# Expert weights of a MoE loop fetched as 2 MB transfers, 16 KB in one piece per partition

## The chip, the cores and the metric

The kernel runs on one core of a Trainium2 chip. The metric is the device time of one execution in microseconds (us). TensorE (PE) multiplies, ScalarE (ACT) and VectorE (DVE) do elementwise work, GpSimd (POOL) does a little, and SyncE (SP) issues nearly all transfers from HBM.

## What is computed

One layer of a chunk-causal encoder over 256 tokens of width 2048: projections, two kinds of attention, gates and a layer norm; then a mixture of 16 experts (each token goes to two), a gated input embedding and a second layer norm. All data are float32. The part that matters here is the mixture:

```python
xt = x.reshape(T, D)                        # T = 256, D = 2048
combine = grouped_top2_combine(xt, w_router, b_router)
moe = jnp.zeros_like(xt)
for e in range(N_EXPERTS):                  # 16
    he = jax.nn.silu(xt @ w1[i, e]) * (xt @ w3[i, e])      # w1, w3: 2048 x 1024
    moe = moe + combine[:, e:e + 1] * (he @ w2[i, e])      # w2: 1024 x 2048
ple = jax.nn.sigmoid(x @ w_ple_gate[i]) * (p[i] @ w_ple[i])
x = layer_norm(ALPHA * x + moe.reshape(B, S, D) + ple, ln2_g[i], ln2_b[i])
```

## The kernel before

The experts are taken two at a time, eight pairs. A pair's weights are 48 MB, fetched as 48 chunks of 1 MB: 16 of w1, 16 of w3 and 16 of w2, the two experts taking turns. The first pair (`FIRST`) is written out by hand, with the matmuls of the input embedding's gate (`ple_gate`, L740) between its steps. The other seven run in a hardware loop, one iteration per pair.

A chunk lives in one of twelve slots of 1 MB (8 KB per partition): six of `ring`, and six that earlier stages no longer use (part of `QKT`, `VB`, two in `XH` and two in `XL`). In the loop SP runs `pair_loads`: for each chunk it waits until TensorE has used the chunk that had the slot (the semaphore `weights_used`), and issues the transfer (L396). A chunk of w1 or w3 is 256 rows of 4 KB and row `k * 128 + p` goes to partition `p`, so each partition receives two pieces of 4 KB. A chunk of w2 is 128 rows of 8 KB, one piece per partition.

On TensorE an iteration is: eight steps `up` on w1 and eight on w3 (L979, two chunks each, one per expert, the two experts side by side in the array's columns); `turn_hidden` (L1002), which transposes the hidden values once DVE has multiplied them (L1394) and copied (L1396, with ACT); then eight steps `down` on w2 (L992). After the first `down` stands `gather` for the next pair (L954), which picks the tokens of the two experts out of `X` and turns them: its stationary operand is `X[:, t, P*k:P*k+P]`, 128 neighbouring columns, and the moving one is a one-hot matrix. The first `gather` of all stands before the first pair. During the first eight steps of an iteration `spread` (L1019) adds the pair before to the sum. Each `up` and `down` waits for its two chunks and adds 2 to `weights_used` at its end, which frees two slots.

Of the kernel before, what the change touches and what calls it, by code (L numbers as in the profile page):

```python
# [14 lines left out]
P = 128  # L15
SEQ, D, FF, PLE = 256, 2048, 1024, 256
CHUNK, HD, HA, KVA, HB = 64, 64, 16, 2, 16
# [8 lines left out]
TT = SEQ // P  # L26
KT = D // P
PANEL = 512
# [11 lines left out]
RING = 6  # L40
RING_LOOP = 12
# [12 lines left out]
K_MOE = K_PG + PG_AHEAD  # L54
W1C = 8
PAIR = 2 * 3 * W1C
UPS = 2 * W1C
K_LOOP = K_PG + PAIR + N_PG
# [23 lines left out]
SLOT_OF = slot_order()  # L82
# [11 lines left out]
def first_at(u):  # L94

    return 2 * u + max(0, u - PG_AHEAD)
# [36 lines left out]
def build(nc, x, p, w_in, w_pa, w_pb, w_o, attn_sinks, relb_table, ln1_g, ln1_b, w_router, b_router,  # L133
          w1, w3, w2, w_ple, w_ple_gate, ln2_g, ln2_b, t5_table, square, bucket, out):
    with ExitStack() as ctx:
        def sb(name, shape, dt=F32):
            return ctx.enter_context(nc.sbuf_tensor(name, shape, dt))
# [10 lines left out]
        ring = sb("ring", [P, RING, CW])  # L148
        X = sb("X", [P, TT, D])
        XH, XH32 = sb_pair("XH", [P, KT, SEQ], F32R, F32)  # L150
        XL, XL32 = sb_pair("XL", [P, KT, SEQ], F32R, F32)
        WH, WH32 = sb_pair("WH", [P, UBUF, UNIT], F32R, F32)
        WL, WL32 = sb_pair("WL", [P, UBUF, UNIT], F32R, F32)
        biasB = sb("biasB", [P, HB, SEQ])
        QKT = sb("QKT", [P, 24, SEQ])
        KA = sb("KA", [P, KVA, SEQ])
        VA = sb("VA", [P, TT, KVA * HD])
        VB = sb("VB", [P, TT, HB * HD])
        gates = sb("gates", [P, 2, KT, SEQ])
        S = sb("S", [P, 2, 2, SEQ])  # L160
        PT = sb("PT", [P, 2, 4, P])
        ident = sb("ident", [P, P])
# [19 lines left out]
        acc = biasB[:, :, :].rearrange("q h k -> q (h k)").rearrange("q (t d) -> q t d", t=TT)  # L182
        ple = QKT[:, 0:16, :].rearrange("q a b -> q (a b)").rearrange("q (t d) -> q t d", t=TT)
        WR = S[:, 1, 0, :].rearrange("q (k e) -> q k e", e=NE)
# [17 lines left out]
        HS = gates[:, 1, 0:4, :].rearrange("q a b -> q (a b)")  # L202
        HT = gates[:, 1, 4:8, :].rearrange("q a b -> q (a b)").rearrange("q (k s) -> q k s", k=FF // P)
        CT = gates[:, 1, 13, :]
        OH = gates[:, 1, 14, :].rearrange("q (t e s) -> q t e s", t=TT, e=2)
# [14 lines left out]
        PS = ctx.enter_context(nc.psum_tensor("PS", [P, 8, 512], F32))  # L220
        B_LOGIT, B_PT, B_Y = 4, 6, 7
        B_H1, B_H3, B_Y4 = 0, 2, 4
# [4 lines left out]
        weights_in = [sem(f"weights_in{s}") for s in range(RING_LOOP)]  # L227
        weights_used = sem("weights_used")
# [61 lines left out]
        def wide(a):  # L290
            return a.rearrange("q a b -> q (a b)")

        slot_at = [ring[:, s, :] for s in range(RING)]
        slot_at += [wide(QKT[:, 16:24, :]), wide(VB[:, :, :])]
        slot_at += [wide(XH32[:, 0:8, :]), wide(XH32[:, 8:16, :]), wide(XL32[:, 0:8, :]), wide(XL32[:, 8:16, :])]
# [4 lines left out]
        def slot_kn(k, n):  # L300
            return slot(k).rearrange("q (k n) -> q k n", n=n)


        @block.sync
        def _(sp):
# [30 lines left out]
            for h in range(2):  # L336
                c = slice(h * (D // 2), (h + 1) * (D // 2))
# [12 lines left out]
            k = K_Q  # L350
# [21 lines left out]
            def expert_chunk(pair, c):  # L372

                m, q, e = c // (2 * W1C), c // 2 % W1C, c % 2
                expert = bass.ds(pair * 2 + e, 1)
                if m < 2:
                    return (w1, w3)[m][0][expert, 2 * P * q:2 * P * (q + 1), :].rearrange("e (k p) n -> p (e k) n", p=P), FF
                return w2[0][expert, P * q:P * (q + 1), :].rearrange("e (k p) n -> p (e k) n", p=P), D

            for n in range(PG_AHEAD):  # L380
                ple_gate_load(K_PG + n, n)
            k, n = K_MOE, PG_AHEAD
            for c in range(PAIR):
                load(k, *expert_chunk(0, c))
                k += 1
                if c % 2 == 1 and PG_AHEAD <= c // 2 < UPS:
                    ple_gate_load(k, n)
                    k, n = k + 1, n + 1
            assert k == K_LOOP and n == N_PG

            def pair_loads(pair, i):

                for c in range(PAIR):
                    src, width = expert_chunk(pair, c)
                    sp.wait_ge(weights_used, i * PAIR + (PAIR + c - RING_LOOP + 1))
                    sp.dma_start(slot_kn(K_LOOP + c, width), src).then_inc(weights_in[SLOT_OF[K_LOOP + c]], 16)  # L396

            with sp.Fori(0, NPAIR - 1) as i:
                pair_loads(i + 1, i)
# [59 lines left out]
        def _(act):  # L459
# [79 lines left out]
            for s in range(32):  # L539
# [11 lines left out]
                if s >= 30:  # L551
                    act.wait_ge(y_ready, 16)
                    act.wait_ge(units_used, 4 * (K_M - 33 + s))
                    operand_hi(QKT, s - 30)
            pt_copy(31)
# [3 lines left out]
            for g in range(2, 4):  # L559
                operand_hi(QKT, g)  # L560

# [138 lines left out]
        def _(pe):  # L700
# [57 lines left out]
            for n in range(4 * K_KVA, 4 * K_Q):  # L758
                pe.wait_ge(lo_ready, n + 1)
                unit(n)  # L760
                for h in range(2):
                    k = 2 * n + h
                    for v in range(2):
                        c = UNIT // 2 * h + P * v
                        for i, (a, b) in enumerate(parts([W[:, n % UBUF, c:c + P] for W in (WH, WL)], [A[:, k, :] for A in (XH, XL)])):
                            mm = pe.matmul(PS[:, 2 * P_KVA + v, 0:SEQ], a, b, start=(k == 0 and i == 0), stop=(k == KT - 1 and i == 2))  # L766
# [4 lines left out]
            for a in range(3):  # L771
                n = min(P, REL_TABLE - P * a)
                mm = pe.matmul(PS[0:HB, B_LOGIT + 1, P * (3 - a) - n:P * (3 - a)], relt[0:n, a, :], flip[0:n, P - n:P],
                               start=True, stop=True)
# [51 lines left out]
            for t in range(TT):  # L826
                mm = pe.transpose(PS[:, B_PT, P * t:P * t + P], VAT[:, P * t:P * t + P], ident[:, :])
# [5 lines left out]
            for s in range(34):  # L833
# [10 lines left out]
                if s < 32:  # L844
                    j, c = s // 4, s % 4
# [16 lines left out]
            for k in range(2):  # L862
                for t in range(TT):
                    mm = pe.transpose(PS[:, B_PT, P * (2 * k + t):P * (2 * k + t) + P], pnat[:, t, P * k:P * k + P], ident[:, :])
# [12 lines left out]
            for c in range(N_PLE):  # L877
                for q in range(4):
                    n = 4 * (K_PLE + c) + q
                    k, b = q // 2, 4 * c + 2 * (q % 2)  # L880
# [3 lines left out]
                    for t in range(TT):  # L884
                        w = [W[:, n % UBUF, :] for W in (WH, WL)]
                        x_ = [A[:, KT - 2 + k, P * t:P * t + P] for A in (XH, XL)]
                        for i, (a, m) in enumerate(parts(x_, w)):
                            mm = pe.matmul(PS[:, b + t, :], a, m, start=(k == 0 and i == 0), stop=(k == 1 and i == 2),  # L888
                                           skip_group_check=True)
# [27 lines left out]
            mm = router(7)  # L917
# [3 lines left out]
            for t in range(TT):  # L921
                mm = pe.transpose(PS[:, B_LOGIT, SEQ + 2 * NE * t:SEQ + 2 * NE * (t + 1)], RL[:, P * t:P * t + P], ident[0:2 * NE, 0:2 * NE])
# [25 lines left out]
            def gather(it, ahead):  # L948

                pe.wait_ge(onehot_ready, it(1, ahead + 1))  # L950
                o = PS[:, 0:4, :].rearrange("q a (k s) -> q (a k) s", s=2 * SLOTS)
                for k in range(KT):
                    for t in range(TT):
                        mm = pe.matmul(o[:, k, :], X[:, t, P * k:P * k + P], OH[:, t, :, :].rearrange("q e s -> q (e s)"),  # L954
                                       start=(k % 4 == 0 and t == 0), stop=(t == TT - 1), skip_group_check=True)
                    if k % 8 == 7:
                        mm.then_inc(gathered, 1)

            def pair_slot(it, first, later):

                return K_MOE + first if it is FIRST else K_LOOP + later

            def pair_arrived(it, first, later):
                k = pair_slot(it, first, later)
                if it is FIRST:
                    arrived(k)
                else:
                    pe.wait_ge(weights_in[SLOT_OF[k]], it(PAIR // RING_LOOP * 16, landing(k) - PAIR // RING_LOOP * 16))

            def up(it, m, c):  # L970


                for e in range(2):
                    pair_arrived(it, first_at(W1C * m + c) + e, 2 * (W1C * m + c) + e)
                for q in range(2):
                    for f in range(2):
                        for e in range(2):
                            k = pair_slot(it, first_at(W1C * m + c) + e, 2 * (W1C * m + c) + e)
                            mm = pe.matmul(PS[SLOTS * e:SLOTS * e + SLOTS, (B_H1, B_H3)[m] + f, :],  # L979
                                           XG[:, 2 * c + q, SLOTS * e:SLOTS * e + SLOTS],  # L980
                                           slot_kn(k, FF)[:, q, PANEL * f:PANEL * f + PANEL],
                                           start=(c == 0 and q == 0), stop=(c == W1C - 1 and q == 1), skip_group_check=True)
                mm.then_inc(weights_used, 2)

            def down(it, c):

                for e in range(2):
                    pair_arrived(it, first_at(UPS) + 2 * c + e, 2 * UPS + 2 * c + e)
                for j in range(NP_):
                    for e in range(2):  # L990
                        k = pair_slot(it, first_at(UPS) + 2 * c + e, 2 * UPS + 2 * c + e)
                        mm = pe.matmul(PS[SLOTS * e:SLOTS * e + SLOTS, B_Y4 + j, :], HT[:, c, SLOTS * e:SLOTS * e + SLOTS],  # L992
                                       slot(k)[:, PANEL * j:PANEL * j + PANEL],
                                       start=(c == 0), stop=(c == W1C - 1), skip_group_check=True)
                mm.then_inc(weights_used, 2)

            def turn_hidden(it):

                for f in range(2):
                    pe.wait_ge(h_ready, it(2, f + 1))  # L1000
                    for b in range(4):
                        mm = pe.transpose(PS[:, B_H1 + f, P * b:P * b + P], HS[:, PANEL * f + P * b:PANEL * f + P * b + P], ident[:, :])  # L1002
                    mm.then_inc(ht_ps, 1)

            def spread_matrix(it):
# [442 lines left out]
```

## Time and profile before

| | |
|---|---|
| median of 3 runs | 1749.88 us (1749.03 to 1751.75) |
| the profiled execution | 1752.07 us |
| its span, first to last instruction | 1749.9 us |
| PE, DVE, ACT busy | 90%, 32%, 25% of the span |
| mean granted TensorE clock | 0.985 of full speed |
| moved from and to HBM | 540.54 MB |

The profile is one execution. The busy shares mix stages with different limits, so the rows below come from single stretches: the seven loop iterations lie between about 860 and 1722 us, and each takes 121.7 us. The granted clock is a share of 2.4 GHz; 0.5 is its lower level, 1.2 GHz.

### The profile page before, as it was taken

To read this page: it belongs to the slowest core of one execution; us is meant where nothing else is said; L and a number is where in the kernel's file an instruction comes from. 1 tells how busy PE (TensorE), PEld (TensorE's weight loads), DVE (VectorE), ACT (ScalarE), POOL (GpSimd) and SP (SyncE) were. 2 spreads that over 40 slices of the span, in tenths; PEclk is the share of its full clock that TensorE was granted. 3 is DMA by queue.
4 is the path that set the end of the run, shared out by engine and by line. 5 is a ranking of instruction groups with operands and counts; after the bars stand their busy time and mean duration, and the time that the engine had idled before them with its cause. 6 is when DMAs were issued, how large, how long until landed. Compare 5 with 4: busy or idle time off the path is not lost.

```text
span 1749.9 us, 22481 instructions
## 1 busy us (share of the span) xinstructions
PE 1581.6 (90%) x8954; PEld 994.0 (57%) x8954; DVE 566.5 (32%) x982; ACT 438.7 (25%) x785; POOL 86.2 (5%) x83
## 2 busy tenths in 40 slices
PE   7999999999999988999997988978879979879885
PEld 7999899999899866665423323324224324233241
DVE  4555566655566675333110001001101100110014
ACT  4444455555555453332100000000000000000001
POOL 1100033222000010000000000000000000000001
PEclk9999999999999998999999999999999999999997
DMA  8755644544655542988999999999999999999993
GB/s 303 258 189 173 193 149 141 191 145 145 228 198 185 192 144 70 366 337 339 418 409 415 415 410 418 412 409 420 410 410 420 410 414 417 410 416 414 410 419 133
DMA packets 156697, 540.54 MB, mean 309 GB/s; under 512 B 11296, under 2 KB 14048, under 8 KB 139488
## 3 DMA queue, kind: packets, MB, share of 16 engines
q1 hardware_dynamic: 155056, 533.36, 79.5%
q0 software_dynamic: 1152, 4.24, 0.7%
q10 hardware_dynamic: 432, 2.16, 0.3%
q8 instruction: 38, 0.62, 0.1%
q14 instruction: 19, 0.16, 0.0%
HBM read 537.58 MB, written 2.15 MB: 308 GB/s over the span
## 4 chain that ended last, share of the span: by engine, by line
PE 61%; DMA 23%; SPq 10%; DVE 3%; issue 2%; ACT 1%; POOL 0%; DVEq 0%; ACTq 0%
PE PS L727 24%; DMA ring<-in_w 15%; PE PS L740 12%; PE PS L992 10%; SPq L396 10%; DMA XL_too<-in_w 7%; PE PS L979 6%; PE PS L954 4%; PE PS L800 1%; PE PS L821 1%; PE PS L811 1%; PE PS L766 1%; PE PS L1002 1%; PE PS L749 0%; PE PS L888 0%
## 5 line engine op out<-in xcount | busy, mean ns | idle before, releaser
L1083 DVE TENSOR_TENSOR WL<-ring,WH 128x512 fp32r<-128x512 f32 x416 | 289.9, 704 | 265.8 <-ACT WH L472 262.1
L472 ACT CAST WH<-ring 128x512 fp32r<-128x512 f32 x416 | 255.4, 620 | 309.0 <-PE PS L727 168.0
L727 PE MATMUL PS<-XH,WH 128*128 128x256 f32 x1152 | 330.7, 287 | 1.6 <-DVE S L1108 1.6
L727 PE MATMUL PS<-XL,WH 128*128 128x256 f32 x1152 | 327.1, 284 | 0.0
L727 PE MATMUL PS<-XH,WL 128*128 128x256 f32 x1152 | 326.8, 284 | 0.0
L979 PE MATMUL PS<-ring,gates 128*64 128x512 f32 x976 | 229.9, 597 | 42.1 <-DMA ring<-in_w 42.1
L727 PEld LDWEIGHTS PS<-XH,WH 128*128 128x128 f32 x1152 | 222.0, 193 | 7.4 <-issue 4.7
L727 PEld LDWEIGHTS PS<-XL,WH 128*128 128x128 f32 x1152 | 222.2, 193 | 0.0
L727 PEld LDWEIGHTS PS<-XH,WL 128*128 128x128 f32 x1152 | 222.2, 193 | 0.0
L979 PEld LDWEIGHTS PS<-ring,gates 128*64 128x64 f32 x976 | 76.5, 136 | 182.6 <-issue 182.5
L992 PE MATMUL PS<-ring,gates 128*64 128x512 f32 x640 | 149.5, 612 | 11.0 <-DVE gates L1396 8.4
L740 PE MATMUL PS<-WH,XH 128*128 128x512 f32 x320 | 127.2, 397 | 0.9 <-DVE WL L1083 0.9
L740 PE MATMUL PS<-WL,XH 128*128 128x512 f32 x320 | 125.3, 392 | 0.0
L740 PE MATMUL PS<-WH,XL 128*128 128x512 f32 x320 | 125.2, 391 | 0.0
L1376 DVE TENSOR_TENSOR biasB<-PS,biasB 128x512 f32<-128x512 f32 x64 | 44.1, 689 | 248.2 <-PE PS L1019 248.2
L979 PE MATMUL PS<-QKT,gates 128*64 128x512 f32 x200 | 90.5, 595 | 20.3 <-DMA VB<-in_w 20.3
L992 PEld LDWEIGHTS PS<-ring,gates 128*64 128x64 f32 x640 | 47.9, 140 | 98.6 <-issue 96.6
L1394 DVE TENSOR_TENSOR gates<-PS,gates 128x512 f32<-128x512 f32 x16 | 10.3, 686 | 277.4 <-PE PS L979 277.4
L979 PE MATMUL PS<-XL_too,gates 128*64 128x512 f32 x336 | 76.7, 597 | 22.9 <-DMA XL_too<-in_w 22.9
L979 PE MATMUL PS<-VB,gates 128*64 128x512 f32 x200 | 91.1, 598 | 0.0
L979 PE MATMUL PS<-XH_too,gates 128*64 128x512 f32 x336 | 76.7, 597 | 15.6 <-DMA XH_too<-in_w 15.6
L438 POOL TENSOR_SCALAR S<-S,rden 128x128 f32<-128x128 f32 (+1 forms) x64 | 62.7, 990 | 326.4 <-DVE rden L1151 326.4
(194 smaller groups left out, 1348.2 us busy)
## 6 DMA issues: line engine op xcount, KB each, us to landing
ring<-in_w SPq DMA_DIRECT2D x202, 1024.0 KB, 18.6
ring<-in_w_in SPq DMA_DIRECT2D x66, 1024.0 KB, 5.2
XH_too<-in_w SPq DMA_DIRECT2D x58, 1024.0 KB, 18.7
XL_too<-in_w SPq DMA_DIRECT2D x58, 1024.0 KB, 18.5
QKT<-in_w SPq DMA_DIRECT2D x33, 1024.0 KB, 18.2
VB<-in_w SPq DMA_DIRECT2D x33, 1024.0 KB, 18.9
ring<-in_w_o SPq DMA_DIRECT2D x12, 1024.0 KB, 5.0
ring<-in_w_ple_gate SPq DMA_DIRECT2D x12, 1024.0 KB, 5.0
```

What stands on the lines that cost most here:

```text
L396: sp.dma_start(slot_kn(K_LOOP + c, width), src).then_inc(weights_in[SLOT_OF[K_LOOP + c]], 16)
L438: last = pool.tensor_scalar(S[:, s % 2, sub, 0:kt * P], S[:, s % 2, sub, 0:kt * P], rden[:, s % 2, sub:sub + 1], None, ALU.mult)
L472: act.copy(WH[:, n % UBUF, :], slot(k)[:, UNIT * q:UNIT * q + UNIT]).then_inc(wh_ready, 1)
L727: mm = pe.matmul(o[:, m, :], a, b, start=(first and q == 0 and m % 2 == 0 and i == 0), stop=(last and q == 3 and i == 2), skip_group_check ...
L740: mm = pe.matmul(ps[:, t, :], a, b, start=(first and q == 0 and i == 0), stop=(last and q == 3 and i == 2), skip_group_check=True)
L766: mm = pe.matmul(PS[:, 2 * P_KVA + v, 0:SEQ], a, b, start=(k == 0 and i == 0), stop=(k == KT - 1 and i == 2))
L800: mm = pe.matmul(PS[:, B_LOGIT + sub, 0:keys], QKT[h, 8 * br + i, P * t:P * t + P], rhs, start=True, stop=True)
L954: mm = pe.matmul(o[:, k, :], X[:, t, P * k:P * k + P], OH[:, t, :, :].rearrange("q e s -> q (e s)"), start=(k % 4 == 0 and t == 0), stop=( ...
L979: mm = pe.matmul(PS[SLOTS * e:SLOTS * e + SLOTS, (B_H1, B_H3)[m] + f, :], XG[:, 2 * c + q, SLOTS * e:SLOTS * e + SLOTS], slot_kn(k, FF)[:, ...
L992: mm = pe.matmul(PS[SLOTS * e:SLOTS * e + SLOTS, B_Y4 + j, :], HT[:, c, SLOTS * e:SLOTS * e + SLOTS], slot(k)[:, PANEL * j:PANEL * j + PANEL],
L1083: dve.tensor_tensor(WL[:, n % UBUF, :], slot(k)[:, UNIT * q:UNIT * q + UNIT], WH[:, n % UBUF, :].bitcast(F32), ALU.subtract).then_inc(wl_r ...
L1376: dve.tensor_tensor(a, PS[:, B_Y4 + j, :], a, ALU.add).then_inc(acc_written, 1)
```

## The change

Chunks are paired: two neighbouring slots take one transfer of 2 MB, which carries 16 KB of one expert to each partition in one piece. For that a block of 512 rows of w1 or w3 is laid out with rows `4p` to `4p + 3` on partition `p`, and a block of 256 rows of w2 with rows `2p` and `2p + 1`. `QKT` and `VB` become one tensor, so that their slots are neighbours. SP waits once for four chunks and then issues two transfers, one per expert. The first pair keeps its 1 MB transfers, now with one piece of 8 KB per partition. As the rows of a weight block are in another order, so must be the other operand: `gather` takes every fourth column of 512, and the transposes of `turn_hidden` every second column of 256.

```diff
-        QKT = sb("QKT", [P, 24, SEQ])
-        VB = sb("VB", [P, TT, HB * HD])
+        QKV = sb("QKV", [P, 24 * SEQ + TT * HB * HD])
+        QKT = QKV[:, 0:24 * SEQ].rearrange("q (a b) -> q a b", b=SEQ)
+        VB = QKV[:, 24 * SEQ:].rearrange("q (t d) -> q t d", t=TT)
...
+        def two_slots(k):
+            s = SLOT_OF[k]
+            assert s % 2 == 0 and SLOT_OF[k + 1] == s + 1
+            if s < RING:
+                return wide(ring[:, s:s + 2, :])
+            return {6: QKV[:, 16 * SEQ:], 8: wide(XH32[:, :, :]), 10: wide(XL32[:, :, :])}[s]
...
                 m, q, e = c // (2 * W1C), c // 2 % W1C, c % 2
                 expert = bass.ds(pair * 2 + e, 1)
+                v, half = q // 2, q % 2
                 if m < 2:
-                    return (w1, w3)[m][0][expert, 2 * P * q:2 * P * (q + 1), :].rearrange("e (k p) n -> p (e k) n", p=P), FF
-                return w2[0][expert, P * q:P * (q + 1), :].rearrange("e (k p) n -> p (e k) n", p=P), D
+                    src = (w1, w3)[m][0][expert, 4 * P * v:4 * P * (v + 1), :].rearrange("e (p k) n -> p e (k n)", k=4)
+                else:
+                    src = w2[0][expert, 2 * P * v:2 * P * (v + 1), :].rearrange("e (p k) n -> p e (k n)", k=2)
+                return src[:, :, D * half:D * half + D], D
+
+            def two_chunks(pair, g):
+                m, v, e = g // W1C, g // 2 % (W1C // 2), g % 2
+                expert = bass.ds(pair * 2 + e, 1)
+                if m < 2:
+                    return (w1, w3)[m][0][expert, 4 * P * v:4 * P * (v + 1), :].rearrange("e (p k) n -> p e (k n)", k=4)
+                return w2[0][expert, 2 * P * v:2 * P * (v + 1), :].rearrange("e (p k) n -> p e (k n)", k=2)
...
             def pair_loads(pair, i):
-                for c in range(PAIR):
-                    src, width = expert_chunk(pair, c)
-                    sp.wait_ge(weights_used, i * PAIR + (PAIR + c - RING_LOOP + 1))
-                    sp.dma_start(slot_kn(K_LOOP + c, width), src).then_inc(weights_in[SLOT_OF[K_LOOP + c]], 16)
+                for g in range(PAIR // 2):
+                    if g % 2 == 0:
+                        sp.wait_ge(weights_used, i * PAIR + (PAIR + 2 * g - RING_LOOP + 4))
+                    sp.dma_start(two_slots(K_LOOP + 2 * g).rearrange("q (e n) -> q e n", e=1),
+                                 two_chunks(pair, g)).then_inc(weights_in[SLOT_OF[K_LOOP + 2 * g]], 16)
...
-                        mm = pe.matmul(o[:, k, :], X[:, t, P * k:P * k + P], OH[:, t, :, :].rearrange("q e s -> q (e s)"),
+                        mm = pe.matmul(o[:, k, :], X[:, t, 4 * P * (k // 4) + k % 4:4 * P * (k // 4 + 1):4], OH[:, t, :, :].rearrange("q e s -> q (e s)"),
...
             def pair_arrived(it, first, later):
-                k = pair_slot(it, first, later)
+                k = K_MOE + first if it is FIRST else K_LOOP + later - later % 2
...
+            def at(m, c, e):
+                return 2 * W1C * m + 4 * (c // 2) + 2 * e + c % 2
+
             def up(it, m, c):
                 for e in range(2):
-                    pair_arrived(it, first_at(W1C * m + c) + e, 2 * (W1C * m + c) + e)
+                    pair_arrived(it, first_at(W1C * m + c) + e, at(m, c, e))
...
             def down(it, c):
                 for e in range(2):
-                    pair_arrived(it, first_at(UPS) + 2 * c + e, 2 * UPS + 2 * c + e)
+                    pair_arrived(it, first_at(UPS) + 2 * c + e, at(2, c, e))
...
-                        mm = pe.transpose(PS[:, B_H1 + f, P * b:P * b + P], HS[:, PANEL * f + P * b:PANEL * f + P * b + P], ident[:, :])
+                        mm = pe.transpose(PS[:, B_H1 + f, P * b:P * b + P], HS[:, PANEL * f + 2 * P * (b // 2) + b % 2:PANEL * f + 2 * P * (b // 2 + 1):2], ident[:, :])
```

## Rows read from the trace of the kernel before

**Rows 1.** The page: DMA share and GB/s in 40 slices; shares of the chain.

```profile
DMA  8755644544655542988999999999999999999993
GB/s 303 258 189 173 193 149 141 191 145 145 228 198 185 192 144 70 366 337 339 418 409 415 415 410 418 412 409 420 410 410 420 410 414 417 410 416 414 410 419 133
...
PE 61%; DMA 23%; SPq 10%; DVE 3%; issue 2%; ACT 1%; POOL 0%; DVEq 0%; ACTq 0%
```

**Rows 2.** Stretches: first with 2 KB pieces, then w1/w3, then w2.

```profile
core 0: us, PE busy (x) PEld busy (x) DVE busy (x) ACT busy (x) POOL busy (x), PEclk, DMA share, GB/s
22.00:34.00 12.00, 10.37 (x76) 9.19 (x76) 5.51 (x10) 4.62 (x10) 1.21 (x2) 0.93 1.05 386
...
990.00:1060.00 70.00, 58.69 (x238) 19.71 (x236) 6.76 (x9) 3.38 (x4) 0.00 (x0) 1.00 1.03 410
1110.00:1180.00 70.00, 58.32 (x236) 19.50 (x232) 6.76 (x9) 3.38 (x4) 0.00 (x0) 1.00 1.03 410
1068.00:1102.00 34.00, 31.08 (x176) 15.72 (x178) 4.75 (x12) 1.97 (x3) 0.00 (x0) 1.00 1.01 421
1190.00:1224.00 34.00, 31.40 (x176) 15.77 (x178) 4.75 (x12) 1.97 (x3) 0.00 (x0) 1.00 1.01 421
```

**Rows 3.** Line L396, the loop's transfers: who waited, and issue to landing.

```profile
  PE PS L979: 100.9, 108
  PE PS L992: 2.6, 4
...
DMA to landing us min/median/max: 13.0/18.7/25.7
```

**Rows 4.** PE in order of time, last steps of w3, turn, start of w2.

```profile
start us, us, engine line op out<-in xcount [idle before <-releaser]
...
942.15 3.65 PE L979 MATMUL PS<-XH_too,gates 128*64 128x512 f32 x16 [1.47 <-DMA XH_too<-in_w]
947.27 3.65 PE L979 MATMUL PS<-XL_too,gates 128*64 128x512 f32 x16 [1.46 <-DMA XL_too<-in_w]
951.80 1.25 PE L1002 MATMUL PS<-ident,gates 128*128 128x128 f32 x8 [0.88 <-DVE gates L1394]
954.14 5.28 PE L992 MATMUL PS<-ring,gates 128*64 128x512 f32 x16 [1.08 <-DVE gates L1396]
959.34 7.41 PE L954 MATMUL PS<-gates,X 128*128 128x128 f32 x64
966.68 3.65 PE L992 MATMUL PS<-ring,gates 128*64 128x512 f32 x16
970.17 0.59 PE L992 MATMUL PS<-QKT,gates 128*64 128x512 f32 x1
```

**Rows 5.** The same view, last iteration: first step of w2, and its end.

```profile
1684.30 5.35 PE L992 MATMUL PS<-ring,gates 128*64 128x512 f32 x16 [1.08 <-DVE gates L1396]
...
1714.66 7.04 PE L992 MATMUL PS<-ring,gates 128*64 128x512 f32 x32
```

**Rows 6.** Stretches at the end of the last iteration's transfers.

```profile
1712.00:1716.00 4.00, 4.00 (x22) 1.34 (x20) 0.00 (x0) 0.00 (x0) 0.00 (x0) 1.00 0.76 317
1716.00:1720.00 4.00, 4.00 (x22) 1.39 (x20) 0.00 (x0) 0.00 (x0) 0.00 (x0) 1.00 0.02 8
```

**Rows 7.** The page, DMA issues: 1 MB transfers, KB each, median us to landing.

```profile
ring<-in_w_in SPq DMA_DIRECT2D x66, 1024.0 KB, 5.2
```

**Rows 8.** PE in order of time: steps of w1 with spread between them.

```profile
876.37 3.65 PE L979 MATMUL PS<-ring,gates 128*64 128x512 f32 x16
879.95 1.13 PE L1019 MATMUL PS<-gates 128*128 128x512 f32 x2
881.01 3.65 PE L979 MATMUL PS<-XH_too,gates 128*64 128x512 f32 x16
```

**Rows 9.** Weight loads of gather, turn and down: ns min/median/max.

```profile
L954 PEld LDWEIGHTS PS<-gates,X x532: 186/192/192, 689.9 to 1696.6; 128*128 128x128 f32 x178
...
L1002 PEld LDWEIGHTS PS<-ident,gates x64: 137/140/143, 834.2 to 1682.8; 128*128 128x128 f32 x64
...
L992 PEld LDWEIGHTS PS<-ring,gates x48: 132/137/137, 1075.8 to 1096.2; 128*64 128x64 f32 x48
```

**Rows 10.** PE in order of time in the first pair: two steps up.

```profile
806.73 3.65 PE L979 MATMUL PS<-ring,gates 128*64 128x512 f32 x16
...
815.98 3.65 PE L979 MATMUL PS<-ring,gates 128*64 128x512 f32 x16
```

**Rows 11.** Stretches: first step of w2 in two iterations, and the first pair.

```profile
954.20:957.50 3.30, 3.30 (x8) 1.02 (x10) 1.13 (x6) 0.00 (x0) 0.00 (x0) 0.51 1.02 425
...
836.30:839.80 3.50, 3.50 (x16) 1.18 (x16) 3.47 (x10) 0.00 (x0) 0.00 (x0) 1.00 0.99 414
725.00:820.00 95.00, 95.00 (x414) 55.69 (x409) 35.04 (x46) 32.04 (x48) 0.00 (x0) 1.00 0.91 342
```

More of the change, by code:

```diff
@@ L977, in up @@
                         for e in range(2):
-                            k = pair_slot(it, first_at(W1C * m + c) + e, 2 * (W1C * m + c) + e)
+                            k = pair_slot(it, first_at(W1C * m + c) + e, at(m, c, e))
                             mm = pe.matmul(PS[SLOTS * e:SLOTS * e + SLOTS, (B_H1, B_H3)[m] + f, :],
@@ L987, in down @@
                 for e in range(2):
-                    pair_arrived(it, first_at(UPS) + 2 * c + e, 2 * UPS + 2 * c + e)
+                    pair_arrived(it, first_at(UPS) + 2 * c + e, at(2, c, e))
                 for j in range(NP_):
                     for e in range(2):
-                        k = pair_slot(it, first_at(UPS) + 2 * c + e, 2 * UPS + 2 * c + e)
+                        k = pair_slot(it, first_at(UPS) + 2 * c + e, at(2, c, e))
                         mm = pe.matmul(PS[SLOTS * e:SLOTS * e + SLOTS, B_Y4 + j, :], HT[:, c, SLOTS * e:SLOTS * e + SLOTS],
```

## The prediction

> **What bounds the kernel now.** I read the page's slices first [rows 1]. From slice 20 on, about 840 us, the DMA share stays at nine tenths or more and the rate between 409 and 420 GB/s until the loop ends. PE is busy too, and the chain gives PE 61% and DMA 23%, but a chain's share does not say which engine would end earlier if the other were faster. So I looked at the seams. In order of time a step of w3 takes PE 3.65 us, and before each PE stands idle 1.47 us for a transfer; one step starts 5.12 us after the other [rows 4], and 2 MB (2.097 MB in decimal units) in 5.12 us is 409.6 GB/s. Who waits for the loop's transfers: PE, 101 us in 108 waits before w1 and w3, 2.6 us in 4 before w2. And a transfer lands 13.0 to 25.7 us after its issue, though 1 MB moves in 2.5 us [rows 3]: five to ten of them are always queued. So **the loop runs at the rate of the DMA engines**, with the queue never empty, and PE has about 15 us to spare per iteration (103.5 / 7). An iteration is 48 MB = 50.33 MB: 33.55 MB of w1 and w3 at 410 GB/s and 16.78 MB of w2 at 421 [rows 2], 81.9 + 39.8 = 121.7 us. The trace agrees: the first step of w2 starts at 954.14 in one iteration and at 1684.30 six later [rows 4, 5], (1684.30 - 954.14) / 6 = 121.7.
>
> **Pieces of 16 KB (the gain).** The rate follows the piece: 386 GB/s with 2 KB, 410 with 4 KB, 421 with 8 KB, each with the engines full (share 1.01 to 1.05) [rows 2]. Per piece on one of 16 engines that is 16 x 2048 / 386 = 84.9 ns, 159.8 ns and 311.3 ns. Doubling adds 74.9 for 2 KB and 151.5 for 4 KB, so it is a straight line, some 9 ns fixed and 37 ns per KB. No loop transfer has a piece of 16 KB. The line gives 311.3 + 303 = 614 ns, 427 GB/s. The nearest row is that of 8 KB: if 16 KB is cut into those, the rate is 421. Below, the piece could be no better than 4 KB (410), since the order in which the memory is read changes as well. I take the line, as three rows lie on it: 50.33 / 0.427 = 117.9 us per iteration, 3.8 saved, seven times: **-27 us**. At 421 it is 119.5, -15 us; at 410 w2 loses 1.1 per iteration, +8 us.
>
> **Two transfers per wait.** SP now waits for four chunks and issues 4 MB. Behind that wait stand only further loads of the loop. The twelve slots are three groups of four. In steady state PE starts a group when it has landed, and two groups, 2 x 9.8 us at 427 GB/s, are queued. PE needs two steps, 2 x 3.5 us (966.68 to 970.17 is one [rows 4]), or 9.2 where spread stands between them (876.37 to 881.01 is 4.64 [rows 8]). Both are under 9.8, so the group is free long before the queue runs dry. The tight place is the turn. Let the last group of w3 land at 0. PE ends it at 7.0 and frees it, so that three groups keep the engines busy until 29.4. Then come the turn, 3.2 us (950.92 to 954.14), the first down 3.5, gather 7.3 (959.34 to 966.68) and the second down 3.5 [rows 4]: the first group of w2 is free at 24.5. An issue into an idle queue lands after 5.2 us [rows 7], of which 2.7 move 1 MB at 386 GB/s, so 2.5 are overhead and bytes flow at 27.0 at the latest. **The lead left is about 2.4 us**, so the cost is zero; without that cover each microsecond of delay there costs one per iteration. One thing can eat it: in this iteration the first down took 5.28 us instead of 3.55, with the granted clock at 0.51, after PE had been mostly idle in the turn; in another it stayed at 1.00 [rows 11]. That is 1.7 us, still inside. PE's idle time, 1.47 us before each step, comes together as 2.8 us before each group of two, so the lower level (1.2 GHz) may be granted more often; a second such stretch would cost about 1 us per iteration, up to 7 in all, and I keep that in the range.
>
> **The end.** The last bytes land at about 1716 [rows 6], and PE ends its last down at 1714.66 + 7.04 = 1721.70 [rows 5], 5.7 later. With groups it must do two steps, 7.0, after the last landing, plus under 1 us from the last byte to the start: 7.0 to 8.0 against 5.7, **+2 us**.
>
> **Strided columns.** No weight load of the trace reads with a stride, so this cost is bounded from both sides. A load of 128 neighbouring columns in gather takes 192 ns and one of 64 columns in down 137, so the second 64 cost 55 and the 128 about 110; gather's spacing is 7.34 us / 64 = 115 ns. So in gather the load already fills the spacing, and whatever a stride adds to it comes out in full. In the turn a load takes 140 [rows 9], 52 ns less, and half the spacing is free: a doubled load would cost nothing there. Low end: zero, or a little below, by 0.1 us. High end: the 110 ns double, and gather takes 64 x 225 ns = 14.4 us, +7.1. I take zero for both. It is the nearest row, the same load without a stride, and the 52 ns by which the turn's load of as many columns is shorter show that gather's reads the columns at half the pace the engine can manage, which leaves time for a new line per column. That is an inference, and the least certain step here.
>
> **Edits with one answer: zero.** The first pair's 8 KB pieces: there a step comes every 9.25 us, set by the gate's matmuls (806.73 to 815.98) [rows 10], while its 3 MB need 2 x 2.56 + 2.7 = 7.8 us, and the engines rest already (342 GB/s) [rows 11]. Without that cover it would be a small gain. The loop's first wait asks for 40 used chunks, not 38: 3.5 us later, with a queue of at least 13 us [rows 3]. Half as many issues on SP, and the merged tensor: nothing waits for them.
>
> **Sum.** -27 + 2 = **-25 us**. The profiled execution took 1752.07 (span 1749.9 and 2.2 around it), so 1727; it lies 2.2 above the median of 1749.88, which is what will be compared: **1725 us**, 1718 to 1733.
>
> **Rivals.**
> A, slower: **the strided load of gather becomes the wait.** It decides at one place, the lead of 2.4 us. With +7.1 us the first group of w2 is freed 4.7 us after the queue has run dry, in each of seven iterations, +33; the very first gather stands alone before the first pair, +7; the tail gets about 2 longer. -25 + 33 + 7 + 2 = +17: 1767, or up to 1772 if the lower clock has eaten the lead. Break-even is at x + 7 (x - 2.4) = 25, x = 5.2 us, or 81 ns per load. For it: the load fills its spacing. Against it: the half pace named above. The Trainium skill ("SBUF — State Buffer", Specifications) says that SBUF is read in lines of 16 bytes and that full bandwidth needs at least two hits per line. Every fourth float32 is one hit per line in gather, every second is two in the turn; by that rule gather pays and the turn does not, and this rival is what it would give if the penalty were a factor of two on the load. No row here shows it.
> B, half the gain: **16 KB is moved as 8 KB pieces.** -15 + 2 = -13: 1737. The line in the rows speaks against it.
> C, no gain: **the rate stays at 410**, because of the order in which memory is read. +8 + 2 = +10: 1760. The rise over three sizes speaks against it.
>
> **How the numbers follow.** Forecast 0.52; A 0.26, of which 0.06 with a stretch so mild that the result lies between 1733 and 1753; B 0.12; C 0.07; something else 0.03, mostly slower. The predicted time is the forecast's. The range must reach past C and into A: 1717 to 1768 leaves out the stronger half of A and a little of the low side, under 2 in 10. A measurement of this kernel tells 0.2% (3.5 us) from no change. Faster: forecast, B and half of mild A, 0.67. Same: 0.05, mild A and mild C. Slower: the rest, 0.28.
>
> **What will show it.** Right: in the loop's stretches of the changed kernel 427 GB/s in w1, w3 and w2 alike, an iteration of 118 us, gather at 7.4 us with a load of 192 ns, PE idle some 2.8 us before every second step, no dip of the DMA share behind the turn. A: gather's load clearly over 192 ns, gather at 10 us or more, and a dip of the DMA share in the middle of w2. B: 421 GB/s everywhere. C: 410 or less. Wrong altogether: a queue that runs dry without a longer gather.

## The result, and the profile after

| | before | changed |
|---|---|---|
| median | 1749.91 us | 1790.32 us (1789.11 to 1790.54, 4 runs) |
| ratio to before | | 1.0229, 95% interval 1.0213 to 1.0245 |
| span of the profiled execution | 1749.9 us | 1788.0 us |

The change made the kernel 2.3% slower; the forecast was 1725 us, the range 1717 to 1768. The page of the changed kernel, DMA share, GB/s in 40 slices and the chain, beside [rows 1]:

```profile
DMA  8755544544755533989999898998998998998982
GB/s 305 250 182 187 189 142 142 190 143 142 263 175 182 193 113 138 353 339 355 384 428 402 373 428 339 430 428 350 429 428 369 429 428 350 429 419 376 428 349 113
...
PE 71%; DMA 22%; DVE 3%; issue 1%; ACT 1%; SPq 0%; POOL 0%; DVEq 0%; ACTq 0%
```

In the loop the slices now go up and down: 428 to 430 GB/s, above anything before, and between them dips to 339 and more. The DMA engines are faster, and they stop. The stretches of one iteration show where (columns as in [rows 2]):

```profile
990.00:1060.00 70.00, 64.77 (x264) 19.88 (x260) 6.76 (x9) 3.75 (x5) 0.00 (x0) 0.97 1.00 428
...
1100.00:1105.00 5.00, 5.00 (x23) 5.00 (x23) 0.00 (x0) 1.01 (x1) 0.00 (x0) 1.00 1.02 433
1105.00:1110.00 5.00, 5.00 (x23) 5.00 (x23) 0.00 (x0) 0.00 (x0) 0.00 (x0) 1.00 0.35 147
1110.00:1115.00 5.00, 5.00 (x24) 2.12 (x25) 1.23 (x1) 0.00 (x0) 0.00 (x0) 1.00 0.00 0
1115.00:1120.00 5.00, 5.00 (x26) 1.72 (x24) 0.00 (x0) 0.00 (x0) 0.00 (x0) 1.00 0.94 341
```

At 428 GB/s, 147 is 1.7 us of five and 341 is 4.0, so the transfers of about 9.3 us are missing, roughly from 1106.7 to 1116.0. Such a stretch without loop data is called a hole below. PE in order of time around that hole, where [rows 4] show before, with one row of the first gather ahead and the last iteration's first and last downs behind:

```profile
682.52 15.20 PE L975 MATMUL PS<-gates,X 128*128 128x128 f32 x64 [1.53 <-DVE gates L1322]
...
1079.94 0.66 PE L1004 MATMUL PS<-XH_too,gates 128*64 128x512 f32 x1 [2.80 <-DMA XL_too<-in_w]
1089.62 1.34 PE L1027 MATMUL PS<-ident,gates 128*128 128x128 f32 x8 [0.89 <-DVE gates L1419]
1092.03 3.65 PE L1017 MATMUL PS<-ring,gates 128*64 128x512 f32 x16 [1.08 <-DVE gates L1421]
1095.62 15.20 PE L975 MATMUL PS<-gates,X 128*128 128x128 f32 x64
1110.75 3.65 PE L1017 MATMUL PS<-ring,gates 128*64 128x512 f32 x16
...
1716.25 3.65 PE L1017 MATMUL PS<-ring,gates 128*64 128x512 f32 x16 [1.07 <-DVE gates L1421]
...
1752.70 7.04 PE L1017 MATMUL PS<-ring,gates 128*64 128x512 f32 x32
```

Gather takes 15.20 us where it took 7.41. Only after it comes the second down, which ends the first group of w2, and only then does SP issue again. SP's queue in order of time (start, duration):

```profile
1088.76 0.33 SPq L416 DMA_DIRECT2D XH_too<-in_w  x1
1089.19 0.38 SPq L416 DMA_DIRECT2D XL_too<-in_w  x1
1114.44 0.81 SPq L416 DMA_DIRECT2D ring<-in_w  x2
```

And the weight loads of gather, in the view of [rows 9], with those of the turn:

```profile
L975 PEld LDWEIGHTS PS<-gates,X x576: 307/330/332, 682.5 to 1734.5; 128*128 128x128 f32 x192
...
L1027 PEld LDWEIGHTS PS<-ident,gates x64: 194/209/219, 839.5 to 1714.8; 128*128 128x128 f32 x64
```

330 ns instead of 192. The whole difference can be told in three stretches of PE's time. The first pair's first down starts at 841.67 instead of 836.25: +5.4, from the gather that stands alone ahead of the pair. (From 682.4 to 687 us the granted clock is 0.50 in both kernels; the plain gather takes 9.94 us at that place and the strided one 15.20, as long as in the loop at 1.00.) From there to the last pair's first down it is 874.6 us instead of 848.1: +26.5. From that down to the end of the last one 43.5 instead of 37.4: +6.1. The sum is 38.0, and the span grew by 38.1. Of the middle part, an iteration at 428 GB/s would be 50.33 / 0.428 = 117.6 us; it is 124.9 on average (874.6 / 7), 7.3 us more per iteration. The holes account for it: measured like the one above, the seven are 3.7, 8.7, 9.3, 8.1, 6.5, 8.2 and 6.4 us long, 7.3 on average.

### The profile page after: what moved, and what is told of

Same layout as the page of the kernel before. It is cut to its first block, busy times and chain, and to the rows that moved or that the text cites. A ratio compares the mean times of both kernels' runs of the same rounds, so it can differ in the third digit from the quotient of the medians.

```text
span 1788.0 us, 21809 instructions
## 1 busy us (share of the span) xinstructions
PE 1657.6 (93%) x8954; PEld 1059.5 (59%) x8954; DVE 566.6 (32%) x982; ACT 438.7 (25%) x785; POOL 86.3 (5%) x83
## 4 chain that ended last, share of the span: by engine, by line
PE 71%; DMA 22%; DVE 3%; issue 1%; ACT 1%; SPq 0%; POOL 0%; DVEq 0%; ACTq 0%
PE PS L748 23%; DMA XL_too<-in_w 21%; PE PS L1004 13%; PE PS L761 12%; PE PS L1017 10%; PE PS L975 8%; DMA ring<-in_w 1%; PE PS L821 1%; PE PS L842 1%; PE PS L832 1%; PE PS L787 1%; PE PS L1044 1%; PE PS L1027 1%; SPq L416 0%; PE PS L770 0%
## 5 line engine op out<-in xcount | busy, mean ns | idle before, releaser
L1004 PE MATMUL PS<-ring,gates 128*64 128x512 f32 x976 | 316.5, 625 | 21.9 <-DMA ring<-in_w 21.9
L1004 PE MATMUL PS<-QKV,gates 128*64 128x512 f32 x400 | 175.2, 602 | 17.9 <-DMA ring<-in_w 17.9
L1004 PE MATMUL PS<-XH_too,gates 128*64 128x512 f32 x336 | 158.1, 623 | 25.9 <-DMA XL_too<-in_w 25.9
L1017 PE MATMUL PS<-ring,gates 128*64 128x512 f32 x640 | 166.4, 594 | 8.3 <-DVE gates L1421 8.3
L1004 PEld LDWEIGHTS PS<-ring,gates 128*64 128x64 f32 x976 | 95.5, 142 | 120.5 <-issue 120.4
L1004 PE MATMUL PS<-XL_too,gates 128*64 128x512 f32 x336 | 158.7, 624 | 0.0
L975 PEld LDWEIGHTS PS<-gates,X 128*128 128x128 f32 x576 | 135.1, 329 | 8.1 <-issue 6.5
L975 PE MATMUL PS<-gates,X 128*128 128x128 f32 x576 | 136.8, 400 | 1.5 <-DVE gates L1322 1.5
L1004 PEld LDWEIGHTS PS<-QKV,gates 128*64 128x64 f32 x400 | 49.8, 137 | 131.8 <-issue 96.7
L1004 PEld LDWEIGHTS PS<-XH_too,gates 128*64 128x64 f32 x336 | 45.6, 142 | 127.6 <-issue 127.6
```

What stands on the lines that cost most here:

```text
L975: mm = pe.matmul(o[:, k, :], X[:, t, 4 * P * (k // 4) + k % 4:4 * P * (k // 4 + 1):4], OH[:, t, :, :].rearrange("q e s -> q (e s)"), start ...
```

## The experiments

All ratios are to the kernel before on the same chip, whose median was 1751.91 us beside the first four runs and 1751.28 beside the last four.

**1. The changed kernel with a plain gather.**

```diff
-  X[:, t, 4 * P * (k // 4) + k % 4:4 * P * (k // 4 + 1):4]
+  X[:, t, P * k:P * k + P]
```

> The changed kernel with one line back: gather reads 128 neighbouring columns of X again (they no longer match the row order of the weight blocks, so the tokens' values meet the wrong rows; all else is computed as before). Theory (the strided load of gather is the wait): gather back to 7.4 us from 14.9, the load to 192 ns from 330; the DMA share no longer dips in w2, or by under 1 us; iteration about 118 us at 428 GB/s against 125; loop -6 to -7 us per iteration, first gather -5, tail -6: about 1728 us, 1722 to 1738. Rival (releasing four chunks at a time starves the queue by itself): the dip stays at 4 us or more per iteration and the time is 1755 or more. Rival (the lower granted clock after PE's longer idle stretches costs the time): the low stretches stay and the time is above 1750.

Measured: 1727.22 us, ratio 0.9864 (0.9846 to 0.9881). This kernel leaves out the reordering of the tokens' values, so its result is not that of the layer. Its load of gather, and stretches of two iterations, the first around the place of the hole:

```profile
L975 PEld LDWEIGHTS PS<-gates,X x576: 186/192/338, 680.5 to 1670.5; 128*128 128x128 f32 x192
```
```profile
1076.00:1086.00 10.00, 10.00 (x78) 8.14 (x78) 1.22 (x1) 1.01 (x1) 0.00 (x0) 1.00 0.99 423
1086.00:1091.00 5.00, 5.00 (x26) 1.72 (x24) 0.00 (x0) 0.00 (x0) 0.00 (x0) 1.00 0.93 334
1091.00:1096.00 5.00, 5.00 (x25) 1.55 (x23) 0.00 (x0) 0.37 (x1) 0.00 (x0) 1.00 0.99 423
1200.00:1300.00 100.00, 90.17 (x377) 29.69 (x377) 7.98 (x10) 3.75 (x5) 0.00 (x0) 0.97 1.01 429
```

One line of the change is worth 63 us. Grouping and piece alone would have brought nearly what was forecast. In this iteration the hole shrinks to 1.1 us (5 x (1 - 334 / 428)); over the seven it is 0.1 to 1.3, so it is not quite gone. The lower granted clock is still there, in eleven short stretches of the loop against thirteen in the changed kernel, so by itself it is not what costs.

**2. The kernel before with the strided gather.**

```diff
-  X[:, t, P * k:P * k + P]
+  X[:, t, 4 * P * (k // 4) + k % 4:4 * P * (k // 4 + 1):4]
```

> The kernel before with one line changed: gather reads every fourth column (the wrong ones for this row order; the rest is unchanged). Theory (the strided load costs 7.5 us per gather, and the loop pays only because the changed kernel has little lead in its queue): with chunks released two at a time the queue has some 15 to 20 us of lead, so the loop hides it; what stays is the first gather, +5 us at the lower clock, and the last iteration, +6: about 1761 us, 1757 to 1768, iteration still 121.7 us. Rival (a longer gather costs its full length in every iteration whatever the queue does): 1750 + 9 x 7.5 = 1810 or more.

Measured: 1764.78 us, ratio 1.0077 (1.0060 to 1.0093); iteration 121.7 us. PE's gather, and the DMA rate beside it:

```profile
1085.97 15.20 PE L954 MATMUL PS<-gates,X 128*128 128x128 f32 x64
```
```profile
1086.00:1101.00 15.00, 15.00 (x66) 14.98 (x64) 0.00 (x0) 1.01 (x1) 0.00 (x0) 1.00 1.02 423
```

The same 15.20 us of strided loads, and the engines run through them at 423 GB/s. So the strided reading does not slow the transfers, and a long gather alone does not slow the loop in steady state: with slots released two at a time the queue outlasts it. (The pieces here are the old ones; the strided gather with the new pieces released two at a time was not run.) What is left is 3.2 us up to the first pair's first down (gather itself takes 5.3 longer, but starts 2.1 earlier), 3.3 in the first iteration of the loop, where the queue has a hole of 3.6 us behind the first pair's own gather, and 6.1 in the tail. The first gather and the tail were expected, at 5 and 6; the hole in the first iteration was not.

**3. Grouping alone**, with the old pieces. The row order of both chunk functions is `(k p)` again, and both strides are gone:

```diff
-  ... 4 * P * v:4 * P * (v + 1), :].rearrange("e (p k) n -> p e (k n)", k=4)
+  ... 4 * P * v:4 * P * (v + 1), :].rearrange("e (k p) n -> p (e k) n", p=P)
```

> The changed kernel with the old row order: 2 MB transfers into two slots, one wait for four chunks, but pieces of 4 KB (w1, w3) and 8 KB (w2), and gather and turn on neighbouring columns; it computes the reference. Theory (grouping alone is nearly free while gather is short): rate 410 and 421 GB/s as before, iteration 121.7 us, no dip or one under 1 us, tail +2: about 1752 us, 1749 to 1758. Rival (grouping starves the queue at the turn): iteration 125 us or more, 1775 or more.

Measured: 1755.57 us, ratio 1.0027 (1.0015 to 1.0040). One iteration's w1 and w3, and its worst stretch:

```profile
1000.00:1060.00 60.00, 53.10 (x202) 16.88 (x204) 5.56 (x9) 2.19 (x3) 0.00 (x0) 0.94 1.03 410
...
1100.00:1105.00 5.00, 5.00 (x26) 1.64 (x24) 0.00 (x0) 0.00 (x0) 0.00 (x0) 1.00 0.94 344
```

2 MB per transfer does not change the rate, 410 GB/s. Grouping costs 0.3%. The trace shows two parts of it: at the end PE needs 9.0 us after the last bytes (about 1720.6 to 1729.6) where it needed 5.7, and two of the seven iterations have a hole of 0.8 or 0.9 us (here 5 x (1 - 344 / 421)).

**4. The changed kernel with gather behind the fourth down.**

```diff
-  if c == 0:
+  if c == 3:
       gather(it, 1)
-  if c == 3:
+  if c == 5:
       spread_matrix(it)
```

> The changed kernel with gather behind the fourth down instead of the first, and the transposes for spread behind the sixth instead of the fourth; it computes the reference. Gather is as long as in the changed kernel. Theory (what costs is that a slow gather stands between the two steps whose end frees the first group of w2): the first two groups of w2 are freed before it, the queue then holds three groups, the dip goes, iteration about 118 us; what stays is the first gather (+5) and the tail (+7 to +10): about 1740 us, 1734 to 1752. Rival (PE's work per iteration, not the queue, sets the pace): iteration stays at 124 to 125 us, about 1790.

Measured: 1761.92 us, ratio 1.0062 (1.0041 to 1.0082). The direction was right, the size was not: 28 us less than the changed kernel, where 50 were expected. An iteration takes 120.3 us (from 842.0 to 1684.1, by seven), not 118, and the hole has moved behind the third group of w2:

```profile
1110.00:1120.00 10.00, 10.00 (x46) 5.72 (x48) 1.23 (x1) 0.00 (x0) 0.00 (x0) 1.00 0.95 403
1120.00:1125.00 5.00, 5.00 (x26) 1.61 (x24) 0.00 (x0) 0.37 (x1) 0.00 (x0) 1.00 0.64 206
1125.00:1130.00 5.00, 5.00 (x26) 1.66 (x24) 1.23 (x1) 1.83 (x2) 0.00 (x0) 1.00 1.01 433
```

2.6 us of it in the middle stretch (5 x (1 - 206 / 428)). Here too the lead had been taken too long (below); the seven iterations, 2.3 us longer each than expected, are most of the miss.

**5. The stride moved out of gather.** ScalarE turns the columns of `X` once, from the scaled copy, when `X` is no longer read in its own order; gather reads neighbours:

```diff
+  for j in range(NP_):
+      act.wait_ge(acc_written, j + 1)
+      act.mul(X[:, :, PANEL * j:PANEL * j + PANEL].rearrange("q t (k p) -> q t k p", k=4),
+              acc[:, :, PANEL * j:PANEL * j + PANEL].rearrange("q t (p k) -> q t k p", k=4), 1.0 / ALPHA).then_inc(turned, 1)
...
+  pe.wait_ge(turned, NP_)
   gather(FIRST, 0)
```

> The changed kernel, with the stride moved out of gather: once X is no longer needed in its own order, ScalarE writes it back with the columns turned (four instructions, from the scaled copy), and gather reads neighbouring columns; it computes the reference. Theory (the load is the price, the order of the rows is not): as with the plain gather, 1727 us, plus the four instructions on ScalarE, which fit into the 13 us in which it waits for gather there: 1724 to 1733. Rival (the turning itself delays the first gather, each instruction several us long through its strided read): up to 10 us more, 1737.

Measured: 1729.92 us, ratio 0.9876 (0.9855 to 0.9897). ScalarE in order of time, the scaled copy and the turning, four instructions each:

```profile
673.40 3.88 ACT L658 ACTIVATE biasB<-X 128x1024 f32<-128x1024 f32 x4
677.18 7.73 ACT L661 ACTIVATE X<-biasB 128x1024 f32<-128x1024 f32 x4
```

Read with a stride of four, the same number of elements takes 1.93 us instead of 0.97. Who releases the first gather shows the cost, here in run 6, which turns `X` in the same way (run 5 has the same 3.47 us), and in the changed kernel above, where DVE's one-hot matrix came last:

```profile
682.23 9.03 PE L980 MATMUL PS<-gates,X 128*128 128x128 f32 x64 [3.47 <-ACT X L661]
```

PE waits 3.47 us, for ScalarE, instead of 1.53: about 2 us. The theory had this work hidden behind the routing; the rival had the right wait at a fifth of its price.

**6. The same, with gather behind the second down.**

```diff
-  if c == 0:
+  if c == 1:
       gather(it, 1)
```

> As the run with turned columns, with gather behind the second down instead of the first; it computes the reference. Theory (with the plain gather the lead is about zero, so the queue still runs dry for 0.5 to 1 us in some iterations): the first group of w2 is freed 7 us earlier, the dips go, iteration 117.6 us instead of 117.9: 0 to 4 us less than the run with turned columns, about 1725 us. Rival (the dips seen are not dry time): no difference.

Measured: 1725.87 us, ratio 0.9859 (0.9843 to 0.9876), the fastest here. Stretches of run 5 and of this one:

```profile
880.00:980.00 100.00, 89.27 (x400) 33.69 (x396) 10.27 (x20) 2.68 (x4) 0.00 (x0) 0.97 0.99 417
```
```profile
880.00:980.00 100.00, 89.24 (x418) 34.84 (x420) 10.26 (x20) 3.05 (x5) 0.00 (x0) 1.00 1.01 427
...
1060.00:1110.00 50.00, 46.98 (x240) 21.45 (x242) 5.97 (x13) 4.17 (x5) 0.00 (x0) 0.97 1.01 429
```

The first fence is run 5, the second run 6, and the stretch of 100 us is the same in both: 417 against 427 GB/s. The last row spans a w2 of run 6. With the first group of w2 freed ahead of gather no hole is left: behind each of the seven first downs of w2 run 6 loses at most 0.1 us, where run 5 still loses up to 2.3. The intervals of runs 5 and 6 overlap, so the gain in time, 4 us by the medians, is likely rather than shown; that the holes are gone is shown.

**7. The load by itself.** The kernel before, a quarter of gather's blocks at each stride:

```diff
+  if k % 4 == 0:    mm = pe.matmul(o[:, k, :], X[:, t, 0:P], ...)
+  elif k % 4 == 1:  mm = pe.matmul(o[:, k, :], X[:, t, 0:2 * P:2], ...)
+  elif k % 4 == 2:  mm = pe.matmul(o[:, k, :], X[:, t, 0:3 * P:3], ...)
+  else:             mm = pe.matmul(o[:, k, :], X[:, t, 0:8 * P:8], ...)
```

> The kernel before with gather reading a quarter of its blocks each at stride 1, 2, 3 and 8 columns (each on a line of its own; the columns are the wrong ones, the rest is unchanged). It measures the load by itself. Theory by the changed kernel's trace (one line of 16 bytes holds four float32; stride 4 cost 330 ns against 192, and in the turn stride 2 cost 209 against 140): the load is dearer from stride 2 on, 192 ns at stride 1, some 260 at 2, 330 at 4 and above, 3 in between or as 4. Rival (two hits per line are free): 192 at stride 2, 330 at 8. Rival (the cost grows with the distance): 8 dearer than 330. Time 1755 to 1765 us.

Loads at strides 1, 2, 3 and 8, ns min/median/max; 1754.52 us in all, just under the time expected, ratio 1.0016 (1.0005 to 1.0026):

```profile
L955 PEld LDWEIGHTS PS<-gates,X x144: 186/192/333, 680.3 to 1695.8; 128*128 128x128 f32 x144
...
L958 PEld LDWEIGHTS PS<-gates,X x144: 196/197/333, 681.1 to 1696.2; 128*128 128x128 f32 x144
...
L961 PEld LDWEIGHTS PS<-gates,X x144: 252/261/331, 682.0 to 1696.9; 128*128 128x128 f32 x144
...
L964 PEld LDWEIGHTS PS<-gates,X x144: 321/336/340, 682.8 to 1697.7; 128*128 128x128 f32 x144
```

The theory fell and the first rival holds: stride 2 is free (197 ns), 3 stands between, 8 costs 336 where 4 cost 330. For this load the number of elements per 16 bytes counts, and hardly the distance. By the Trainium skill ("SBUF — State Buffer", Specifications) full bandwidth needs two hits per line of 16 bytes; for this load the trace agrees, at each of the four strides. The load of the turn does not fit it: with two hits per line it grew from 140 to 209 ns. The iteration stayed at 121.7 us.

**8. The piece without the grouping.** The kernel before with the new row order in chunks of 1 MB, 8 KB in one piece, released two at a time, and `X` turned as in run 5; the turn reads every second column, as in the changed kernel:

```diff
-  return (w1, w3)[m][0][expert, 2 * P * q:2 * P * (q + 1), :].rearrange("e (k p) n -> p (e k) n", p=P), FF
+  src = (w1, w3)[m][0][expert, 4 * P * v:4 * P * (v + 1), :].rearrange("e (p k) n -> p e (k n)", k=4)
...
+  return src[:, :, D * half:D * half + D], D
```

> The kernel before with the new row order in chunks of 1 MB, 8 KB in one piece per partition, each released two at a time as before, and gather on turned columns as in the run with turned columns; it computes the reference. Theory (the rate follows the piece alone): 421 GB/s in all of the loop, iteration 119.5 us, no dip, tail as before: 1750 - 15 = 1735 us, 1731 to 1740. Rival (2 MB per transfer makes the rate, not the piece): 410 GB/s in w1 and w3, 1750.

Measured: 1734.54 us, ratio 0.9913 (0.9894 to 0.9932). W1 and w3, then w2:

```profile
990.00:1060.00 70.00, 60.00 (x246) 20.22 (x244) 5.53 (x8) 1.56 (x3) 0.00 (x0) 1.00 1.01 422
1068.00:1102.00 34.00, 32.34 (x182) 16.38 (x184) 4.58 (x12) 1.97 (x3) 0.00 (x0) 1.00 1.01 422
```

422 GB/s in both, iteration 119.3 us: the rate follows the piece and not the size of the transfer. Run 3 (2 MB, 4 KB pieces, 410) is the other half of that proof.

## Why the prediction was wrong

**The step that failed** is "Strided columns": of the two bounds, zero and a doubled load, it took zero. The upper one was close: it gave gather 14.4 us, and from its start to that of the next down 15.1 were measured (1095.62 to 1110.75), 236 ns per step against the 225 of that bound. The reason given was that the turn's load of 128 columns is 52 ns shorter than gather's, so that gather's reading must leave time for a new line per column. The changed kernel and run 7 show that it does not: with one element per line the load is 138 and 144 ns longer. The comparison was between two kinds of load, and it said nothing on a stride. The row that should have decided stood beside it: gather's load already filled its spacing of 115 ns, so an addition would come out; of the 138 ns, about 120 did. Run 1 is the proof that this is what costs, and run 2 that it costs in the loop only where the queue's lead is short.

**Rival A named the mechanism and its place**, but not its size: 1767 to 1772 against 1790.32. It had the queue empty for 4.7 us per iteration; it was 7.3 on average. Two terms were short. The first is the lead of 2.4 us in "Two transfers per wait". It counted from PE's start of the last w3 group as if its bytes had ended at that moment. In the changed kernel's trace PE starts that group at 1079.94 and three groups of 9.8 us would keep the engines busy until 1109.3, but they stop at 1106.7, 2.6 us earlier; in the loop's five other iterations before the last the same count gives 1.4 to 2.0. The second is the lower clock (1.2 GHz), which the prediction priced at 1 us: in this iteration (granted 0.56 from 1079.94 to 1083.8) the two steps and the turn take 12.1 us (1079.94 to 1092.03) and not 10.2. Four of these six iterations have it, with holes of 8.1 to 9.3 us; in the other two the granted clock stays at 1.00, the same work takes 10.4, and the holes are 6.4 and 6.5. So the lead was 1 us at most, and gone where the clock falls. Runs 1 and 3 show it, with holes of up to 1.3 and 0.9 us though gather is short: the prediction's sign of being wrong altogether, a queue that runs dry without a longer gather, is there too, but small.

**Pieces of 16 KB:** right. 427 GB/s by the straight line, 428 measured; half the gain (B) and none (C) are out. Run 8 shows the same line at 8 KB.

**The end:** the +2 us were right in kind and a little short. In run 1, with its plain gather, the last bytes land at about 1687 and PE ends its last down at 1695.7, 8.7 us later where it was 5.7. The whole came to -24.7 there against the -25 of the sum, so its two terms together held, for a kernel that lacks the stride.

**The turn at stride 2:** nothing, as taken, and by the bound that the prediction gave: the load did grow, 140 to 209 ns, and the free half of the spacing took it (the transposes of a turn take 1.34 us, 1.25 before).

**Edits with one answer:** the first pair costs nothing but its two gathers. PE's wait in front of a group came out at 2.80 us, as foreseen.

## What to carry to other kernels

A transfer laid out for long pieces moves its reordering somewhere else, and there it must be priced per element: look for the operation that has no slack in its spacing before a stride is put into it. Where a queue's lead hides a step, count the lead from the last byte and not from the start of the consumer, and put the long step behind the release and not ahead of it. Here a one-time turning of the operand and gather behind the second down made the slower change into one 1.4% faster than the kernel before (run 6).

## What the runs showed that was not expected

- Two elements per 16 bytes are not free for every load: in gather stride 2 costs 5 ns (192 to 197), in the turn, whose load is shorter, 69 ns (140 to 209).
- ScalarE pays for the stride too: 1.93 us instead of 0.97 for 1024 elements per partition at stride 4.
- The same twelve slots hide the whole of the longer gather in steady state when two are released at a time (run 2, 423 GB/s beside it), and leave the queue empty for 7.3 us per iteration when four are, with the new pieces.
- With 4 MB per wait the lower granted clock comes in eleven stretches of the loop of run 1, against three before and none in the loop of run 8, which has pieces of 8 KB released two at a time. In run 1 it costs little; in the changed kernel, where the queue runs dry, it adds about 2 us to the hole.
